# An encoder layer on eight cores: the memory loaded in one layout and x in one layout

## What was changed

The token-major load of the memory and the transposed load of x are dropped. The transposed memory now lands in other buffers than `stage`; ScalarE squares it in place, and 32 products with a column of ones sum the squares into PSUM bank 5. The token-major x is loaded into `stage` earlier, ahead of weight tile 5 and between the next ones, and TensorE transposes it in 64 blocks of 128x128 into PSUM banks 6 and 7 during units 9 to 16; ScalarE and VectorE read the split and `own_x` from there.

```diff
--- before.py
+++ after.py
@@ -47,6 +47,7 @@
 RAW_SLOTS = 9
 UNIT_SLOTS = 3
 WARM_UP = 8
+XT_BANK = (6, 7, 6, 7, 6, 7, 6, 7)
 
 LATE_SLOTS = (34, 37, 45, 49, 50, 51, 52, 53, 58)
 
@@ -134,7 +135,7 @@
 Y_AT = [(12, 1, 85), (0, 5, 98), (4, 5, 106), (8, 6, 111)]
 
 
-def build_layer(nc, wstream, memT, mem_tok, xT_in, x_in, vec, consts, maskb, gate_w, wg2s, bias_in, out):
+def build_layer(nc, wstream, memT, x_in, vec, consts, maskb, gate_w, wg2s, bias_in, out):
     with ExitStack() as ctx:
         def sb(name, shape, dt=F32):
             return ctx.enter_context(nc.sbuf_tensor(name, shape, dt))
@@ -164,7 +165,6 @@
         A_px = following(px_place, "A_px", [P, KT, GH, TQ])
         A_late = following(px_place, "A_late", [P, 2, 4, CH])
         stage = sb("stage", [P, KT * T])
-        stage_T = stage[:].rearrange("p (k t) -> p k t", k=KT)
         quarters = stage[:].rearrange("p (i t c) -> p i t c", i=4, t=NT)
         raw_ring = sb("raw", [P, RAW_SLOTS, 4, CH])
         w_place = next_place()
@@ -203,8 +203,8 @@
         soft = following(early_place, "soft", [P, GH, 2, T])
         soft_flat = soft.rearrange("p h d t -> p (h d t)")
         junk = soft_flat.rearrange("p (i c) -> p i c", c=CH)
-        xT = [a.rearrange("p (k t) -> p k t", t=T) for a in (soft_flat, squares[:])]
-        m_tok = [k_e[:].rearrange("p h d t -> p (h d t)"), memory[:].rearrange("p i c -> p (i c)")]
+        mem_in_T = [a.rearrange("p (k t) -> p k t", t=T) for a in (soft_flat, squares[:])]
+        mem_quarter = [a[:, 1024 * j:1024 * (j + 1)] for a in (soft_flat, squares[:]) for j in range(2)]
         la = squares[:].rearrange("p (h d t) -> p h d t", h=GH, d=2)
         keys_of = {MK: keys, GKEY: keys, NKEY: na_v[:]}
         sq_keys = {MK: gla_kT.rearrange("p h t -> p (h t)").rearrange("p (t c) -> p t c", t=NT),
@@ -262,14 +262,13 @@
         hi_ready, lo_ready, unit_done = sem("hi_ready"), sem("lo_ready"), sem("unit_done")
         raw_first, memT_first = sem("raw_first"), sem("memT_first")
         memT_landed = [sem(f"memT_landed{i}") for i in range(4)]
-        mem_tok_landed = [sem(f"mem_tok_landed{t}") for t in range(NT)]
-        xT_landed = [sem(f"xT_landed{i}") for i in range(4)]
         x_landed = [sem(f"x_landed{i}") for i in range(4)]
         vec_landed, const_landed, mask_landed = sem("vec_landed"), sem("const_landed"), sem("mask_landed")
         gate_landed, wg2_landed, bias_landed = sem("gate_landed"), sem("wg2_landed"), sem("bias_landed")
         xres_zeroed, out_stored = sem("xres_zeroed"), sem("out_stored")
         zeroed, cum_zeroed = sem("zeroed"), sem("cum_zeroed")
-        m_summed, rstd_m_ready = sem("m_summed"), sem("rstd_m_ready")
+        m_squared, m_dotted, m_summed, rstd_m_ready = (sem(n) for n in "m_squared m_dotted m_summed rstd_m_ready".split())
+        xT = sem("xT")
         x_summed, x_ssq_moved, x_ssq_ready, rstd_x_ready = (sem(n) for n in
                                                             "x_summed x_ssq_moved x_ssq_ready rstd_x_ready".split())
         mT_hi, mT_lo, xT_hi, xT_lo = sem("mT_hi"), sem("mT_lo"), sem("xT_hi"), sem("xT_lo")
@@ -336,39 +335,26 @@
 
             first = wstream[0].rearrange("p (k c) -> p k c", c=CH)
             x_q = x_in.rearrange("i p (t c) -> i p t c", t=NT)
-            sp.dma_start(stage[:, 0:512], memT[0, :, 0:512]).then_inc(memT_first, 16)
+            sp.dma_start(mem_quarter[0][:, 0:512], memT[0, :, 0:512]).then_inc(memT_first, 16)
             sp.dma_start(raw[0][:, 0:2], first[:, 0:2]).then_inc(raw_first, 16)
-            sp.dma_start(stage[:, 512:1024], memT[0, :, 512:1024]).then_inc(memT_landed[0], 16)
+            sp.dma_start(mem_quarter[0][:, 512:1024], memT[0, :, 512:1024]).then_inc(memT_landed[0], 16)
             sp.dma_start(raw[0][:, 2:4], first[:, 2:4]).then_inc(raw_landed[0], 16)
             for i in range(1, 4):
-                sp.dma_start(stage[:, 1024 * i:1024 * (i + 1)], memT[i]).then_inc(memT_landed[i], 16)
+                sp.dma_start(mem_quarter[i], memT[i]).then_inc(memT_landed[i], 16)
                 load(i)
-
-            def load_xT(i):
-                sp.dma_start(xT[i // 2][:, 4 * (i % 2):4 * (i % 2) + 4].rearrange("p k t -> p (k t)"), xT_in[i]
-                             ).then_inc(xT_landed[i], 16)
-
             load(4)
-            load(5)
-            for t in range(NT):
-                sp.dma_start(m_tok[t], mem_tok[t]).then_inc(mem_tok_landed[t], 16)
-            load(6)
-            load_xT(0)
-            load(7)
-            load_xT(1)
             sp.dma_start(const[:], consts).then_inc(const_landed, 16)
-            load(8)
-            load_xT(2)
-            load(9)
-            load_xT(3)
-            sp.dma_start(gate_raw, gate_w.rearrange("p (k r) -> p k r", r=RANK)).then_inc(gate_landed, 16)
-            sp.wait_ge(mT_lo, 8)
             for i in range(4):
                 sp.dma_start(quarters[:, i], x_q[i]).then_inc(x_landed[i], 16)
+                if i < 3:
+                    load(5 + i)
+            sp.dma_start(gate_raw, gate_w.rearrange("p (k r) -> p k r", r=RANK)).then_inc(gate_landed, 16)
+            load(8)
+            load(9)
             for n in range(10, TILES):
                 load(n)
                 if n == 15:
-                    sp.wait_ge(xT_lo, 8)
+                    sp.wait_ge(m_dotted, 1)
                     sp.dma_start(wg2, wg2s.rearrange("p (d c) -> p d c", d=2)).then_inc(wg2_landed, 16)
                 if n == 20:
                     sp.dma_start(bias, bias_in.rearrange("p (j k) -> p j k", k=T)).then_inc(bias_landed, 16)
@@ -393,7 +379,7 @@
             for dst, k, q, w in ((gain_na, V_NK, V_NQ, ND), (gain_mem, V_MK, V_MQ, MD)):
                 link(pool.tensor_scalar(dst, vcol[:, k:k + 1], w ** -0.5, None, ALU.mult))
                 pool.tensor_tensor(dst, dst, vcol[:, q:q + 1], ALU.mult).then_inc(gains_ready, 1)
-            pool.wait_ge(m_summed, 2)
+            pool.wait_ge(m_summed, 1)
             pool.memset(cum[:, :, 0, T - 1:T], 0.0)
             pool.memset(cum[:, :, 1, TQ:TQ + 1], 0.0).then_inc(cum_zeroed, 1)
             inv_rms(ssq_m, rstd_m, D, rstd_m_ready)
@@ -479,8 +465,6 @@
                     r = {MK: rstd_m, MV: rstd_m, GKEY: rstd_x2}.get(c, rstd_x)
                     if c == MK:
                         act.wait_ge(rstd_m_ready, 1)
-                    if c == MV:
-                        act.wait_ge(m_summed, NT)
                     if c == GKEY:
                         act.wait_ge(rstd_x_ready, 2)
                         act.wait_ge(keyT, 1)
@@ -512,24 +496,22 @@
                         act.wait_ge(memT_first, 16)
                     if u % 2 == 0 and u or u == 1:
                         act.wait_ge(memT_landed[u // 2], 16)
-                    stationary_hi(u, lambda k: stage_T[:, k, :], V_MEM, mT_hi)
+                    stationary_hi(u, lambda k: mem_in_T[k // 8][:, k % 8, :], V_MEM, mT_hi)
                 if u in SPLIT:
                     split(u)
-                if u in (13, 14):
-                    t = u - 13
-                    act.wait_ge(mem_tok_landed[t], 16)
-                    act.activation(m_tok[t], m_tok[t], ACT.Square, accum_out=ssq_m[:, t:t + 1]).then_inc(m_summed, 1)
+                if 8 <= u < 12:
+
+                    act.wait_ge(mT_lo, 2 * (u - 8) + 2)
+                    act.activation(mem_quarter[u - 8], mem_quarter[u - 8], ACT.Square).then_inc(m_squared, 1)
                 if 12 <= u < 20:
 
                     b = u - 12
-                    if b % 2 == 0:
-                        act.wait_ge(xT_landed[b // 2], 16)
+                    act.wait_ge(xT, b + 1)
                     act.wait_ge(unit_done, UNITS.index((MV, b)) + 1)
-                    stationary_hi(b, lambda k: xT[k // 8][:, k % 8, :], V_ATTN, xT_hi)
+                    stationary_hi(b, lambda k: ps[:, XT_BANK[k // 2], (k % 2) * T:(k % 2 + 1) * T], V_ATTN, xT_hi)
                 if u in (28, 29):
                     t = u - 28
                     if t == 0:
-                        act.wait_ge(xT_lo, 8)
                         for landed in x_landed:
                             act.wait_ge(landed, 16)
                     else:
@@ -701,18 +683,20 @@
             for u in range(U_END):
                 if u < 8:
                     dve.wait_ge(mT_hi, u + 1)
-                    stationary_lo(u, lambda k: stage_T[:, k, :], V_MEM, mT_lo)
+                    stationary_lo(u, lambda k: mem_in_T[k // 8][:, k % 8, :], V_MEM, mT_lo)
                 if u in SPLIT:
                     split(u)
                 if 12 <= u < 20:
                     b = u - 12
                     dve.wait_ge(xT_hi, b + 1)
-                    if b % 2 == 0:
-                        k = slice(2 * b, 2 * b + 4)
-                        dve.tensor_tensor(own_x[:, k, :], xT[b // 4][:, 2 * b % 8:2 * b % 8 + 4, 0:TQ],
-                                          vcol[:, V_ATTN + k.start:V_ATTN + k.stop].unsqueeze(2).to_broadcast([P, 4, TQ]),
```

(38 more changed lines are left out.)

## The computation

```python
def rms_norm(x, g):
    xf = x.astype(jnp.float32)
    y = xf * lax.rsqrt(jnp.mean(xf * xf, axis=-1, keepdims=True) + RMS_EPS)
    return (y * g.astype(jnp.float32)).astype(x.dtype)
...
def memory_group(q_in, mem, mem_norm, mem_wkv, q_norm, k_norm, out_norm):
    q = rms_norm(split_heads(q_in, MEM_HEADS), q_norm)
    kv = rms_norm(mem, mem_norm) @ mem_wkv
    k_m, v_m = jnp.split(kv, 2, axis=-1)
    k_m = rms_norm(split_heads(k_m, MEM_HEADS), k_norm)
    ...
def reference(x, mem, attn_norm, w_in, ...):
    xn = rms_norm(x, attn_norm[l])
    proj = xn @ w_in[l]                    # 5152 columns
    (g_q, g_k, g_v, g_r, g_f, g_b, n_q, n_k, n_v, m_q) = jnp.split(proj, split_points, axis=-1)
    y_gla = gla_group(g_q, g_k, g_v, g_r, g_f, g_b, ...)
    y_na = natten_group(n_q, n_k, n_v, ...)
    y_mem = memory_group(m_q, mem, mem_norm[l], mem_wkv[l], ...)
    x = x + jnp.concatenate([y_gla, y_na, y_mem], axis=-1) @ w_out[l]
    h = rms_norm(x, ffn_norm[l])
    gate, up = jnp.split(h @ ffn_w13[l], 2, axis=-1)
    return x + (jax.nn.silu(gate) * up) @ ffn_w2[l]
```

## Baseline

| | before |
|---|---|
| time, median of 3 runs | 597.65 us (597.39 to 613.5) |
| profiled execution: its own time | 604.03 us |
| profiled execution: span of the slowest core (6) | 601.8 us, the others 595.0 to 601.1 |
| TensorE busy | 499.1 us (83%), 2354 matmuls |
| TensorE weight loads | 238.2 us |
| VectorE, ScalarE, GpSimd busy | 111.2, 132.5, 35.4 us |
| DMA moved | 192.95 MB, mean 321 GB/s |
| chain that ended last | DMA 55%, TensorE 41% |

### One profiled run, no edit

One profiled execution on the slowest core, in us unless ns is written; L12 is line 12 of the kernel. 1 busy time (PEld: TensorE's weight loads), 2 busy tenths in 40 slices (PEclk: granted clock), 3 DMA queues, 4 the chain that ended last, 5 costly groups with the idle time before them and its releaser, 6 DMA issues.

```text
span 601.8 us, 5825 instructions; the slowest of 8 cores (595.0 to 601.8 us)
## 1 busy us (share of the span) xinstructions
PE 499.1 (83%) x2354; PEld 238.2 (40%) x2354; DVE 111.2 (18%) x182; ACT 132.5 (22%) x219; POOL 35.4 (6%) x45
## 2 busy tenths in 40 slices
PE   8999789999999999999997676767766777677665
PEld 3786466566656574433432121212222222222221
DVE  2736432494432002111000000000000000000002
ACT  4638262852331424002100000000000000000010
POOL 1002200220321010100000000000000000000000
PEclk9999999999999999999999999999999999999999
DMA  7999999999989999999999999999999999999992
GB/s 197 328 332 331 336 323 329 334 325 315 316 273 297 313 340 330 337 340 331 327 337 336 340 339 337 337 328 339 342 334 330 338 334 340 336 333 330 339 338 83
DMA packets 31034, 192.95 MB, mean 321 GB/s; under 512 B 3296, under 2 KB 3424, under 8 KB 9504
## 3 DMA queue, kind: packets, MB, share of 16 engines
q1 hardware_dynamic: 31008, 192.58, 96.7%
HBM read 192.31 MB, written 0.26 MB: 320 GB/s over the span
## 4 chain that ended last, share of the span: by engine, by line
DMA 55%; PE 41%; SPq 2%; DVE 1%; ACT 1%; issue 0%; DVEq 0%
DMA raw<-wstream 27%; PE ps L889 17%; DMA A_late<-wstream 11%; PE ps L882 11%; DMA stage<-wstream 6%; DMA soft<-xT_in 6%; DMA k_e<-wstream 5%; PE ps L944 3%; PE ps L896 3%; PE ps L1087 2%; PE ps L902 1%; SPq L333 1%; PE ps L1022 1%; PE ps L999 1%; SPq L344 1%; PE ps L1037 1%
## 5 line engine op out<-in xcount | busy, mean ns | idle before, releaser
L889 PE MATMUL ps<-raw,x1T_s 128*64 128x512 f32 x352 | 85.8, 604 | 29.7 <-DMA raw<-wstream 29.6
L882 PE MATMUL ps<-w_hi,A_hi 128*128 128x512 f32 x160 | 64.9, 405 | 6.4 <-DVE w_lo L686 6.3
L882 PE MATMUL ps<-w_lo,A_hi 128*128 128x512 f32 x160 | 62.5, 391 | 0.0
L882 PE MATMUL ps<-w_hi,A_lo 128*128 128x512 f32 x160 | 62.4, 390 | 0.0
L697 DVE TENSOR_TENSOR hT_s<-ps,silu_g 128x256 f32<-128x256 f32 x11 | 4.7, 425 | 303.7 <-PE ps L896 303.7
L686 DVE TENSOR_TENSOR w_lo<-raw,w_hi 128x1024 fp32r<-128x1024 f32 x38 | 49.4, 1306 | 52.8 <-ACT w_hi L466 52.6
L889 PEld LDWEIGHTS ps<-raw,x1T_s 128*64 128x64 f32 x352 | 21.4, 136 | 84.6 <-DMA raw<-wstream 59.2
L466 ACT ACTIVATE w_hi<-raw 128x1024 fp32r<-128x1024 f32 x38 | 39.6, 1053 | 42.0 <-DMA raw<-wstream 31.3
L889 PE MATMUL ps<-raw,own_x 128*64 128x512 f32 x152 | 39.1, 627 | 1.8 <-DMA raw<-wstream 1.8
L882 PEld LDWEIGHTS ps<-w_hi,A_hi 128*128 128x128 f32 x160 | 30.0, 188 | 24.4 <-DVE w_lo L686 11.9
L889 PE MATMUL ps<-w_late,x1T_s 128*64 128x512 f32 x120 | 28.6, 603 | 10.8 <-DMA w_late<-wstream 10.8
(11 more groups left out here) (187 smaller groups left out, 488.3 us busy)
## 6 DMA issues: line engine op xcount, KB each, us to landing
raw<-wstream SPq DMA_DIRECT2D x106, 1024.0 KB, 25.7
w_late<-wstream SPq DMA_DIRECT2D x21, 1024.0 KB, 33.2
A_late<-wstream SPq DMA_DIRECT2D x14, 1024.0 KB, 32.6
keys_gla<-wstream SPq DMA_DIRECT2D x9, 1024.0 KB, 25.6
k_e<-wstream SPq DMA_DIRECT2D x8, 1024.0 KB, 32.8
memory<-wstream SPq DMA_DIRECT2D x8, 1024.0 KB, 25.5
stage<-wstream SPq DMA_DIRECT2D x7, 1024.0 KB, 33.4
stage<-x_in SPq DMA_DIRECT2D x4, 512.0 KB, 21.2
```

The lines of the kernel that those rows point to most:

```text
L882: mm = pe.matmul(ps[:, BANK[c] + t, :], tokens(2 * q + k, part, t), w[:, s, k, :], start=q == 0 and k == 0 and n == 0, stop=q == 7 and k = ...
L889: mm = pe.matmul(ps[k * TQ:(k + 1) * TQ, bank, :], stationary(k), raw[slot[u // 2]][:, 2 * (u % 2) + k, :], start=first, stop=last)
```

## On the chip

The kernel now needs 1.2% more time.

The changed kernel took 604.8 and 606.27 us, against 597.39 to 600.83 us of the kernel before: ratio 1.0123, 95% interval 1.0081 to 1.0164. A second comparison on another chip gave 1.0114 (1.0076 to 1.0151), 603.25 against 594.31 to 597.43 us. So a kernel that loads 4.2 MB less is about 7 us slower.

The account below looks back on a forecast made before the run. TensorE was taken to bound the kernel from 77.7 to 311.8 us, then weight-tile transfers. Added work of 13.4 us less 7 us won gave +6, taken as +4: 601.5 us, range 593 to 608 us.

Parts of the forecast that it names:

- The saved transfers are worth nothing at the end: 4.19 MB fewer transfers in the first 60 us, 12.6 us of DMA, are given back where the ring is full.
- The end follows TensorE's position near 190 us: What counts for the end is how much earlier or later TensorE reaches about 180 to 200 us.
- What TensorE wins: Between 45 and 90 us, 6.5 us idle and some 1.8 us of lowered clock; 7 us taken as won.
- The transposes: Added TensorE work: 64 transposes, at 0.87 us for 8, cost 7.0 us.
- The products with ones: Added TensorE work: 32 one-column products with the 128x128 stationary, at 0.20 us each, cost 6.4 us.
- The sum: TensorE's added work less its wins: 13.4 - 7 = +6 us, taken as +4 for some overlap of weight loads.
- The strongest way to the other side: Ring's full moment shallow, saved transfers reach the end: 12.6 us less, about 585 us; faster by over 2% given 0.06.

## Looking back

### Why the time came out as it did: right about the bound, with two terms mis-sized

**What caused the outcome.** The change makes TensorE do more work before the point at which the ring of weight tiles is full, and the ring ties the weight stream to TensorE there. The 32 one-column products that sum the squares of the memory are the main part: they took 11.2 us on core 0 (8.5 to 11.5 us on the eight cores, 9.9 in the mean), and the unit of 12 products of 512 columns behind them 5.15 us instead of 2.78, with a granted clock that fell to 0.50. With 30 of the 32 left out, the kernel took 596.21 us, 0.9966 of before, where the changed kernel takes 1.0123 and, in a second comparison, 1.0114. With the memory's whole part undone and x's part kept it took 597.41 us, 0.9970 of before (0.9937 to 1.0003).

**The saved transfers are worth nothing at the end: held.** The prediction read this from a DMA share of 0.86 at 165 to 180 us, beside SyncE waiting 37.8 us for slots that TensorE frees. (It also called TensorE's chain of work from 77.7 us on free of gaps; at 112.1 us it passes through VectorE for 2.0 us, with TensorE idle for 0.3, and nothing hangs on that.) After the change the DMA share from 75 to 200 us fell from 0.97 to 0.82 in the mean of the eight cores. That is 18 us more idle time, against 12.6 us saved plus 5.9 us by which TensorE is later. The kernel with the memory's part undone moves 2.1 MB more than the one with 30 products left out, and took 1.2 us more, not 6.3. With 3.1 MB put back into the changed kernel that nothing reads, it took 605.02 and 606.0 us against 604.8 and 606.27; the interval of that run is wide (1.0020 to 1.0268 of before). The loss isn't due to SyncE's new wait for the products behind weight tile 15 either: with the wait moved three tiles on, the kernel took 603.40 us against 603.25 us on the same chip.

**The end follows TensorE's position near 190 us: held between the kernels of this study.** The last of the products whose operands are split starts, in the mean of the cores, at 189.6 us with 30 one-column products left out and at 196.6 us with all 32 kept but spread over four units; those kernels took 596.21 and 603.76 us on one chip, so 7.0 us in position went with 7.6 us in time. Against the kernel before, each variant ended 1 to 4 us later than its position says (the changed one is 5.9 us later in position and some 7 us in time). These remainders are near the width of the intervals (two within, two a little beyond), the positions come from one profile each, and what the remainders are was not settled.

**What TensorE wins: 7 us forecast, 8.9 us on core 0.** Ahead of weight tile 11 it is no longer idle for 5.2 us (3.1 for tile 10, 1.3 for the split of tile 11, 0.8 for GpSimd) and eight folded products (those for the core's own tokens) there no longer run at half the clock (1.7 us); the unit of tile 11 behind them is 1.9 us shorter for the same reason. In the mean of the eight cores it wins 8.5 us.

**The transposes: a miscount.** The prediction priced 64 transposes at 7.0 us. There are 32, and they took 3.5 us; the price of 0.11 us for each was right. A count of operations is best multiplied out from the shapes: 16 k-tiles by 2 token tiles.

**The products with ones: the term that failed.** The prediction took 0.20 us from a single one-column product, made that 6.4 us, and then took 2.4 us off the whole sum for overlap of weight loads. The product it was read from stood alone and had a stationary of 64x64 and not 128x128, so the price was right by some luck. At the full clock it was right: spread in groups of eight, 16 records took 1.68 us, 0.21 us for a product, 6.7 us for all. The Trainium skill, page "TensorE: Matmul & The Clock Gate", section "LDWEIGHTS (loading the stationary operand)", gives the time of a load in ns as the columns of the stationary divided by 1.2; for 128 columns and two records that is an estimate of 0.21 us, and the trace agrees. What was missed is the clock. In a closed stretch the same 32 products took the granted clock from 1.00 to 0.50 (1.2 GHz of 2.4; 0.71 is the mean of the 5 us in which it fell), which on core 0 cost 4.5 us in the products and 2.4 us in the unit behind them: 13.6 us instead of 6.4. In the mean of the eight cores it was 9.9 + 2.2 = 12.1 us. It was the products and not the transposes beside them: with 30 products left out and all transposes kept, the clock stayed at 1.00 from 55 to 60 us on all cores. What the clock alone is worth at the end is not shown: with the products spread the clock held through them, but TensorE then waited 2.0 us for VectorE, and the kernel took 603.76 us, 1.0112 of before (1.0056 to 1.0168), which its interval does not tell from the changed kernel. There was no overlap to take off: in that stretch weight loads were busy 5.00 of 5.00 us.

**The sum.** Forecast: 6.4 + 7.0 - 7 = 6.4, lowered to +4 us. Measured on core 0: 13.6 + 3.5 - 8.9 = 8.2 us, and the timeline shows 8.0. In the mean of the eight cores: 12.1 + 3.5 - 8.5 = 7.1 us, and the timeline shows 5.9; the difference lies ahead of unit 17 and was not taken apart. On core 0 the two errors in the costs, +7.2 and -3.5, half cancelled, so the range held by some luck. Had the transposes been counted rightly, the forecast would have been about +0.5 us, no change.

**The strongest way to the other side**, that the saved transfers carry through to about 585 us, did not occur: even with 30 products left out the kernel was at 596 us.

### What to carry to other kernels

Bytes saved ahead of a point where the prefetch ring is full don't reach the end: look for a stretch with a DMA share clearly under 1 behind the saved transfers, and count what TensorE gains or loses up to there instead. A sum over partitions by products with a column of ones costs a full weight load for each 128x128 block, 0.21 us in f32 here. Thirty-two in a row also cost the clock here, for themselves and for what follows, and spreading them only helps as far as nothing else then holds TensorE up.

### What the runs showed of the hardware

The granted clock fell while TensorE was never idle by the profile: between 60 and 65 us TensorE was busy 5.00 of 5.00 us on core 0, weight loads too, in the stretch of one-column products, and the clock was 0.50 (0.50 to 0.52 on the eight cores). On core 0 it came back towards the end of the next unit of 512-column products. In groups of eight, with 12 products of 512 columns in between, it stayed at 1.00 on all cores. The Trainium skill, page "TensorE: Matmul & The Clock Gate", section "What's actually happening", has the gate set by how busy TensorE has been recently. The busy share that the profile shows was full here and the clock fell all the same, so in this trace a full share doesn't mean that the clock is kept.

A wait of 2.0 us of TensorE, in the same place of the same kernel, cost the clock on some cores and not on others. With the products spread, the unit behind it took 3.9 to 4.35 us on five of the eight cores and 2.78 us on three; with the products cut, 4.2 to 4.35 us on three and 2.78 us on five. What decides between them no run here shows.
